# Norm sums of a streaming encoder step: GpSimd adds the squares of four row blocks, TensorE sums two blocks in place of eight

**Trace summary.** How to read it: one execution, slowest core, us unless ns; L and a number is a source line. 1 busy time by engine, 2 the same in 40 slices (tenths; PEclk the granted TensorE clock), 3 DMA queues, 4 the chain that set the end, 5 groups by cost and what they waited for, 6 DMA issues and landing times.

```text
span 2072.7 us, 38383 instructions
## 1 busy us (share of the span) xinstructions
PE 2028.5 (98%) x14285; PEld 1982.6 (96%) x14285; DVE 1169.3 (56%) x2016; ACT 691.9 (33%) x1371; POOL 711.9 (34%) x732
## 2 busy tenths in 40 slices
PE   7999999999999999999999889999999999999997
PEld 7999999999999999899988889999999999999996
DVE  6755445545666676754446554674444544666665
ACT  6333333333112134633335432343333333311112
POOL 2255555563112200322122530046555555421110
PEclk9999999999999999999999999999999999999998
DMA  7122212226322120333232623212212222622202
GB/s 254 43 85 72 93 62 75 80 79 231 121 84 83 43 73 28 108 98 99 86 97 88 189 67 106 74 63 77 79 62 83 72 93 83 233 99 101 93 0 97
DMA packets 151957, 194.62 MB, mean 94 GB/s; under 512 B 11449, under 2 KB 117465, under 8 KB 151873
## 3 DMA queue, kind: packets, MB, share of 16 engines
q1 hardware_dynamic: 144176, 173.85, 25.5%
q0 software_dynamic: 7696, 19.63, 3.0%
HBM read 142.43 MB, written 50.96 MB: 93 GB/s over the span
## 4 chain that ended last, share of the span: by engine, by line
PE 91%; DVE 3%; issue 3%; ACT 2%; DMA 1%; POOL 0%; SPq 0%; DVEq 0%; ACTq 0%; POOLq 0%
PE bank L248 29%; PE bank L249 28%; PE bank L250 28%; PE bank L2264 1%; PE bank L2283 1%; PE bank L2274 1%; PE bank L743 1%; PE bank L283 1%; DMA XIN<-in_x_prompt 1%; DVE YO L2182 1%; PE bank L2206 0%; DVE WN L2082 0%; PE bank L2364 0%; PE bank L2372 0%; PE bank L2374 0%
## 5 line engine op out<-in xcount | busy, mean ns | idle before, releaser
L1194 DVE SCALAR_TENSOR_TENSOR X<-bank,X 128x362 f32<-128x362 f32 (+1 forms) x528 | 275.1, 533 | 192.6 <-PE bank L250 192.6
L248 PE MATMUL bank<-HH,WGH 128*128 128x362 f32 (+2 forms) x808 | 264.5, 327 | 1.5 <-DVE X L2095 1.5
L250 PE MATMUL bank<-HH,WGL 128*128 128x362 f32 (+2 forms) x808 | 255.3, 316 | 0.0
L249 PE MATMUL bank<-HL,WGH 128*128 128x362 f32 (+2 forms) x808 | 255.2, 316 | 0.0
L248 PE MATMUL bank<-FC,WR 128*128 128x272 f32 x768 | 223.0, 290 | 1.0 <-issue 0.7
L250 PE MATMUL bank<-FC,WR 128*128 128x272 f32 x768 | 222.3, 289 | 0.0
L249 PE MATMUL bank<-FC,WR 128*128 128x272 f32 x768 | 221.5, 288 | 0.0
L589 DVE TENSOR_TENSOR PV<-bank,PV 128x272 f32<-128x272 f32 x280 | 122.6, 439 | 147.9 <-PE bank L250 107.7
L656 POOL TENSOR_TENSOR SA<-SA,PV 128x272 f32<-128x272 f32 x160 | 136.2, 871 | 112.9 <-DVE PV L589 109.8
L248 PEld LDWEIGHTS bank<-HH,WGH 128*128 128x128 f32 x808 | 153.1, 189 | 16.7 <-issue 13.9
L469 DVE TENSOR_TENSOR WR<-RAWU,WR 128x512 fp32r<-128x512 f32 x100 | 86.4, 864 | 131.5 <-ACT WR L464 131.5
(11 more groups left out here) (350 smaller groups left out, 5577.7 us busy)
## 6 DMA issues: line engine op xcount, KB each, us to landing
asp<-SA SPq DMA_DIRECT2D x44, 544.0 KB, 3.1
AR<-asp SPq DMA_DIRECT2D x22, 1088.0 KB, 5.0
RAWG<-in_w_gate SPq DMA_DIRECT2D x22, 1024.0 KB, 5.9
RAWU<-in_w_up SPq DMA_DIRECT2D x22, 1024.0 KB, 5.2
RAWDe<-in_w_down SPq DMA_DIRECT2D x12, 1024.0 KB, 4.9
RAW<-in_w_in SPq DMA_DIRECT2D x22, 512.0 KB, 3.7
RAWDo<-in_w_down SPq DMA_DIRECT2D x10, 1024.0 KB, 5.0
xsp<-X SPq DMA_DIRECT2D x8, 1088.0 KB, 6.9
```

The costliest lines, as they stand in the source:

```text
L248: nc.tensor.matmul(bank[:, 0:w], w_hi, rhs_hi, start=first, stop=False)
L249: nc.tensor.matmul(bank[:, 0:w], w_hi, rhs_lo, start=False, stop=False)
L250: return nc.tensor.matmul(bank[:, 0:w], w_lo, rhs_hi, start=False, stop=last)
L1194: nc.vector.scalar_tensor_tensor(out=x, in0=BANK[DOWN_BANK[i % 6]][:, 0:w], scalar=0.5, in1=x, op0=ALU.mult, op1=ALU.add).then_inc(s_.xadd, 1)
```

**Timings so far.**

- median of three runs: 2077.08 us (2073.39 to 2077.32)
- profiled execution: 2074.57 us, span 2072.7 us
- TensorE busy: 2028.5 us, 98%
- VectorE busy: 1169.3 us, 56%
- ScalarE busy: 691.9 us, 33%
- GpSimd busy: 711.9 us, 34%
- chain that ended last: TensorE 91%, VectorE 3%, issue 3%, ScalarE 2%
- granted TensorE clock, mean: 0.991
- TensorE busy from 740 to 795 us: 55.00 of 55.00 us
- TensorE busy from 1248 to 1350 us: 102.00 of 102.00 us

**Reference program.**

```python
def _rmsnorm(x, g):
    xf = x.astype(jnp.float32)
    y = xf * lax.rsqrt(jnp.mean(xf * xf, axis=-1, keepdims=True) + EPS)
    return (y * g.astype(jnp.float32)).astype(x.dtype)

def _swiglu_half(x, g, w_gate, w_up, w_down):
    h = _rmsnorm(x, g)
    return 0.5 * ((jax.nn.silu(h @ w_gate) * (h @ w_up)) @ w_down)

def _in_proj(x, g_mix, w_in, b_i, b_f):
    h = _rmsnorm(x, g_mix)
    z = h @ w_in
...
        xp = xp + _swiglu_half(xp, g_ffn1[l], w1_gate[l], w1_up[l], w1_down[l])
        dp, kp, vp, Cp, n_p, mp = _mix_prompt(xp, rows, *mix_w)
        xp = xp + dp
        xp = xp + _swiglu_half(xp, g_ffn2[l], w2_gate[l], w2_up[l], w2_down[l])
        xp = _rmsnorm(xp, g_final[l])
```

**Modification.** GpSimd now adds the squares, in place: within each half of four blocks it adds blocks 2 and 3 to blocks 0 and 1, and then block 1 to block 0. TensorE sums the two blocks that are left, one of each half. Three sums are issued at other places: the mixer's second after the last chain of the down projection (it was after the sixth of eight), its third after the projection's third chain (it was after the first), and the second FFN's fourth after the second chain (it was after the first). The first chain of the projection on a tile waits for the first low half at its start and for the second one before its fifth row block. ScalarE squares each half as before, and the number of squares, roots and reciprocals is unchanged.

```diff
--- before.py
+++ after.py
@@ -220,7 +220,7 @@
 
         s_ = named("f", "g_in u_in sc hi lo mm cp ev wsum silu mul a_out0 a_out1 "
                    "a_in0 a_in1 d_in0 d_in1 ahi alo dhi dlo dmm xadd")
-        st = named("st", "sq ss rs rc dg rb ht bhi blo whi wlo pm silu mul tv thi tlo")
+        st = named("st", "sq add ss rs rc dg rb ht bhi blo whi wlo pm silu mul tv thi tlo")
         x_out = [[sem(f"x_out{j}{kh}") for kh in range(2)] for j in range(2)]
         norm = named("n", "hi lo0 lo1")
         zin = [sem(f"z_in{s}") for s in range(4)]
@@ -277,11 +277,18 @@
             t0, w = NTILE[n]
             if n == 2:
                 pe.wait_ge(st.rs, 4 + 1)
-            for k in range(KT):
-                if k % 4 == 0:
-                    pe.wait_ge(st.sq, 9 + 2 * n + k // 4 + 1)
-                mm = nc.tensor.matmul(BANK[NORM_BANK[n]][:, 0:w], ONES[:, :], SQH[:, k, t0:t0 + w], start=(k == 0), stop=(k == KT - 1))
+            for h in range(2):
+                pe.wait_ge(st.add, 4 * n + 2 * h + 2)
+                mm = nc.tensor.matmul(BANK[NORM_BANK[n]][:, 0:w], ONES[:, :], SQH[:, 4 * h, t0:t0 + w], start=(h == 0), stop=(h == 1))
             mm.then_inc(st.ss, 1)
+
+        def norm_add(pool, n, h):
+            t0, w = NTILE[n]
+            k = 4 * h
+            pool.wait_ge(st.sq, 9 + 2 * n + h + 1)
+            nc.gpsimd.tensor_tensor(SQH[:, k:k + 2, t0:t0 + w], SQH[:, k:k + 2, t0:t0 + w], SQH[:, k + 2:k + 4, t0:t0 + w], ALU.add).then_inc(st.add, 1)
+            pool.wait_ge(st.add, 4 * n + 2 * h + 1)
+            nc.gpsimd.tensor_tensor(SQH[:, k, t0:t0 + w], SQH[:, k, t0:t0 + w], SQH[:, k + 1, t0:t0 + w], ALU.add).then_inc(st.add, 1)
 
         def norm_reciprocal(dve, n):
             dve.wait_ge(st.rs, 4 + n + 1)
@@ -302,11 +309,6 @@
             dve.wait_ge(s.hi, 2 * n + h + 1)
             nc.vector.tensor_tensor(HL[:, 4 * h:4 * h + 4, t0:t0 + w], SQ[h][:, :, 0:w], HH[:, 4 * h:4 * h + 4, t0:t0 + w].bitcast(F32),
                                     ALU.subtract).then_inc(s.lo1 if h else s.lo0, 1)
-
-        def norm_wait(engine, s, n):
-
-            engine.wait_ge(s.lo0, n + 1)
-            engine.wait_ge(s.lo1, n + 1)
 
 
 
@@ -738,10 +740,16 @@
 
         def start_sum(pe, n):
             for kh in range(2):
-                pe.wait_ge(st.sq, 15 + 2 * n + kh + 1)
-                for k in range(4):
-                    mm = nc.tensor.matmul(BANK[4 + n][:, 0:HT], ONES[:, :], SQT[:, kh, k], start=(kh == 0 and k == 0), stop=(kh == 1 and k == 3))
+                pe.wait_ge(st.add, 12 + 4 * n + 2 * kh + 2)
+                mm = nc.tensor.matmul(BANK[4 + n][:, 0:HT], ONES[:, :], SQT[:, kh, 0], start=(kh == 0), stop=(kh == 1))
             mm.then_inc(st.ss, 1)
+
+        def start_add(pool, n, kh):
+            done = 12 + 4 * n + 2 * kh
+            pool.wait_ge(st.sq, 15 + 2 * n + kh + 1)
+            nc.gpsimd.tensor_tensor(SQT[:, kh, 0:2], SQT[:, kh, 0:2], SQT[:, kh, 2:4], ALU.add).then_inc(st.add, 1)
+            pool.wait_ge(st.add, done + 1)
+            nc.gpsimd.tensor_tensor(SQT[:, kh, 0], SQT[:, kh, 0], SQT[:, kh, 1], ALU.add).then_inc(st.add, 1)
 
         def scale_row(f, n):
             return RSF[:, n // 2, n % 2 * HT:(n % 2 + 1) * HT] if f else BANK[4 + n][:, 0:HT]
@@ -887,10 +895,10 @@
 
         def start_pe_pair(pe, f):
             if f:
-                start_chain(pe, f, 0, 0, 0)
-                start_sum(pe, 3)
-                for i in range(1, 4):
+                for i in range(4):
                     start_chain(pe, f, 0, 0, i)
+                    if i == 1:
+                        start_sum(pe, 3)
             else:
                 start_chain(pe, f, 0, 0, 0, between=lambda: start_roots(pe, 1))
                 start_transpose(pe, 6)
@@ -1270,9 +1278,11 @@
 
             return (j - 4) // 4 + 1 if j % 4 == 0 else (j - j % 4) // 4 + 1 + (j % 4 == 1)
 
-        def unit_chain(pe, n, slot, bank, tiles=NTILE, k0=0, k1=KT):
+        def unit_chain(pe, n, slot, bank, tiles=NTILE, k0=0, k1=KT, second=None):
             t0, w = tiles[n]
             for k in range(k0, k1):
+                if k == 4 and second is not None:
+                    pe.wait_ge(second, n + 1)
                 mm = three_pass(bank, w, WGH[:, slot, k], WGL[:, slot, k], HH[:, k, t0:t0 + w], HL[:, k, t0:t0 + w], k == k0, k == k1 - 1)
             mm.then_inc(z.mm, 1)
 
@@ -1456,6 +1466,9 @@
             pool.dma_start(o[8][0, 0, 0:HD], a["cache_v"][0, 0, HD:P]).then_inc(m_.cout, 16)
             pool.wait_ge(s_.dlo, 22)
             nc.gpsimd.memset(RAW4[:, 1, :, :], 0.0).then_inc(z.padded, 1)
+            for n in range(3):
+                for h in range(2):
+                    norm_add(pool, n, h)
 
             flat = lambda ap: ap.rearrange("p h d -> p (h d)")
 
@@ -1592,6 +1605,9 @@
             pool.dma_start(o[9][0, 0].rearrange("h d e -> d h e"), CNS[:, :, 0:LD]).then_inc(m_.cout, 16)
             pool.dma_start(o[10][0, 0].rearrange("h d -> d h"), CNS[:, :, LD]).then_inc(m_.cout, 16)
 
+            for n in range(4):
+                for kh in range(2):
+                    start_add(pool, n, kh)
             pool.wait_ge(m_.cout, 96)
 
             up_pool(pool, 1)
@@ -2192,7 +2208,7 @@
             down_pe(pe, 0)
             pe_down(pe, 0, LAST, 0, 0)
             pe_down(pe, 0, LAST, 0, 1, between=lambda: norm_sum(pe, norm, 0), at=4)
-            pe_down(pe, 0, LAST, 0, 2, between=lambda: norm_sum(pe, norm, 1), at=5)
+            pe_down(pe, 0, LAST, 0, 2, between=lambda: norm_sum(pe, norm, 1), at=KT - 1)
 
             def head_sums(c):
 
@@ -2229,8 +2245,9 @@
                 nc.tensor.transpose(BANK[6][0:DEC, 2 * P:3 * P], KTT[:, SEQ:T], IDENT[:, :]).then_inc(vk.tr, 1)
 
             for c, (j, n) in enumerate(M1):
-                if c < 12 and c % 4 == 0:
-                    norm_wait(pe, norm, n)
+                opens = c < 12 and c % 4 == 0
+                if opens:
+                    pe.wait_ge(norm.lo0, n + 1)
                 pe.wait_ge(z.lo, j)
                 if c < 4:
                     pe.wait_ge(s_.xadd, 24 * LAST + 18 + c + 1)
@@ -2239,12 +2256,12 @@
                 else:
                     pe.wait_ge(z.sqc, NORMED.index(c - 4) + 1)
                     pe.wait_ge(z.zg, NORMED.index(c - 4) + 1)
-                unit_chain(pe, n, j % 4, BANK[c % 4])
+                unit_chain(pe, n, j % 4, BANK[c % 4], second=norm.lo1 if opens else None)
                 if c == C1 - 1:
                     gate_columns()
                 if c - 1 in NORMED:
                     head_sums(c - 1)
-                if c == 0:
+                if c == 2:
                     norm_sum(pe, norm, 2)
                 if c == VK_AFTER:
                     values_by_token()
```

**After the run.** The kernel now needs 0.66% less time.

The changed kernel takes 2061.40 us (median of four runs, 2060.84 to 2064.29) against 2076.74 us for the kernel before: the ratio is 0.9934, 95% interval 0.9918 to 0.9950, that is 15.3 us by the medians and 10 to 17 us by the interval. Faster by some 0.7%, as forecast and within the range; the time is 3.4 us above the likeliest case, 2058 us.

A forecast was written before the change was run, and what follows sets the result against it. TensorE was taken to bound the kernel where the change acts: 10.3 us saved in the mixer and 10.4 us in the second FFN, 20.7 us, less about 2 us of waits, leaves 19 us: 2058 us, range 2053 to 2066.

The forecast's parts named there:

- the likeliest case: Whole kernel: predicted time 2058 us, range 2053 to 2066; chance of faster 0.94.
- what the prediction summed: TensorE's norm sums: a quarter of passes stays; three mixer sums save 10.3 us, four FFN sums 10.4 us, together 20.7 us.
- The term that was mis-sized: TensorE's new waits at the FFN's sums, the projection's opening and a head sum: about 2 us in all.
- The step that failed: GpSimd, idle there, does a half's two additions in about 3.5 us in the mixer, 2.6 us in the FFN.
- only some 3.5 us earlier: Mixer: VectorE's chain from the first root comes some 3.5 us earlier, while TensorE arrives 6.9 us earlier.
- the strongest way to end slower: GpSimd's additions, slowed by busy VectorE, make TensorE wait over 3 us at each of seven sums: 2085 us; slower 0.02.
- Waiting for the first low half alone: Projection opening: four row blocks start on the first low half, hiding most of the gap between TensorE and VectorE.
- The head sum: After the mixer's moved third sum: ScalarE, held by the third root, may delay a head sum by 1 us.
- The allowance in the second FFN: Second FFN: up to half a microsecond of waiting each at sums 2 and 3, counted from 0.

**Why the prediction was right, and which term was too small.**

**The main cause of the gain** is what the prediction summed: TensorE had no idle time around the norms, a sum of eight blocks held it 4.59 us in the mixer and 3.46 us in the second FFN, and of the changed sums those that did not wait held it 0.94 and 0.71 us. The forecast left a quarter of each, which makes 20.7 us off the path for seven sums; by these holds it is 21.9. Changed alone, the FFN's four sums took 10.0 us off 2076.55 us (ratio 0.9953, 0.9938 to 0.9967), and the mixer's three 5.8 us (0.9975, 0.9964 to 0.9985). Together the kernel went from 2076.74 to 2061.40 us (0.9934, 0.9918 to 0.9950).

**The term that was mis-sized is the waiting.** The prediction allowed 2 us in all: half a microsecond each at the FFN's third and fourth sum, 1 us at a head sum, and next to nothing at the opening of the projection. The trace of the changed kernel has 5.5 us of new idle time on TensorE: 0.26 us in the first mixer sum, 1.48 and 1.39 us at the opening, 1.54 us at a head sum, 0.85 us in the FFN's third sum. 20.7 less 5.5 is 15.2 us; 15.3 were measured. That they agree to 0.1 us is luck: the interval of the measured gain is 10 to 17 us, the saved passes are put a little low, and the idle time leaves out part of the waits. Read from start to start in the two traces, the stretch from the first mixer sum to the third head sum takes 53.36 us in place of 58.30, and that from the FFN's first sum to its third chain 41.22 in place of 50.92: 14.6 us gained, so that 7.3 of the 21.9 us went into waits.

**The step that failed: GpSimd was priced as an engine of its own.** The prediction took the additions at GpSimd's slower rate, found them in time, and let VectorE's chain run at its old durations, "only some 3.5 us earlier" than before. It did name additions slowed by a busy VectorE as the strongest way to end slower, at over 3 us for each of the seven sums; that VectorE would be slowed by the additions it did not consider. In the trace the additions were on their own faster than estimated, 1.76 and 0.97 us for a half of the mixer where 3.5 us were allowed. But VectorE's scaling of four blocks took 3.97 us in place of 2.12 beside them, and the second low half 2.84 in place of 1.66. The first root came 3.1 us earlier and the second low half only 0.07 us earlier, at 773.63, while TensorE stood at the opening at 768.56, 6.3 us earlier than before. With the additions left out (sums over 256 of the 1024 features, the root's scale raised to match), and all else as in the changed kernel, the two VectorE operations took 2.12 and 1.67 us, the opening waited 0.21 us in place of 2.87, the waits for GpSimd were gone, and the kernel took 2057.34 us. So the collisions account for some 3.8 of the 5.5 us of idle time; from start to start the same two stretches took 5.1 us less without the additions. This run takes away the additions' own time too, but the waits for GpSimd were shorter than what VectorE had added: 0.26 us where the addition was drawn out by 0.85, and 0.85 us where two were drawn out by 1.78 together.

**Waiting for the first low half alone** at the opening, and for the second before the fifth row block, does what the prediction said: with both halves waited for at the start, the opening waited 5.14 us in one piece, 2.27 us more. It hid that much, and could not hide the rest, because the low halves came later than the forecast had them.

**The head sum** was foreseen at 1 us and waited 1.54. The cause named, the third sum's new place, is one of two, each enough alone. With the additions left out and the sum at its new place the wait was 1.53 us. With the additions and the sum moved one chain earlier it stayed at 1.25 us, since VectorE took up the third reciprocal only when the second tile's lows were done. With the sum moved earlier and no additions on GpSimd, the wait was gone.

**The allowance in the second FFN** was up to half a microsecond each at the third and fourth sum; the third waited 0.85 us. The fourth held TensorE 1.09 us in place of 0.71, so it waited 0.38 us, which the trace does not show as idle time. At the third one the additions of the half that came last took 2.21 and 1.69 us, where they take 1.35 and 0.77 us alone: the same collision, and here it is GpSimd's delay that TensorE waited for.

**What stays open** is the stretch between. The two profiled executions are 10.3 us apart, less than the 15.3 us of the medians. In them the lead over the kernel before is 4.4 us at the first attention scores (876.52 against 880.90) and 1.3 us at the first square for the second FFN (1248.32 against 1249.58). That can't be put down to the change: in the kernel with only the FFN part changed, the same square came at 1253.28, 3.7 us later than before, with the same work ahead of it. The timed runs of the mixer part alone (5.8 us) show that its gain holds to the end.

**What to carry to other kernels.**

Work moved from a full TensorE to an idle GpSimd is not free where VectorE sits on the same path: price VectorE's two-input operations beside it as waiting for the whole addition, and ask which of the two is on the path. The gain of a shorter sum is the passes that go, less whatever the engine behind it (here root, reciprocal, scaling, split) can't do earlier. A wait for operands in the order in which they are used is a cheap hedge: here it hid 2.3 us.

**What the runs showed of the hardware.**

VectorE and GpSimd seem to take turns, each for whole instructions, when VectorE reads two operands from SBUF. The low half of a weight was issued at 752.49, in the middle of an addition from 751.79 to 753.55, and ended at 754.63, 1.08 us after that addition (alone it takes 1.21 us). The next addition, issued at 753.63, ended at 755.45, 0.82 us after the low half (alone 0.97 us). The second low half shows the same with the additions around it: 770.79 to 773.63 beside 770.34 to 772.10, then 772.18 to 774.45. What VectorE reads once from SBUF was not touched: the reciprocal took 2.43 us beside an addition as without one, and three updates of X from a PSUM bank 1.35 us in both traces, and neither drew out the addition beside it (1.75 us).

The Trainium skill says so: its page "SBUF — State Buffer", section "Who interferes with whom", has VectorE and GpSimd share one pair of ports as "an exclusive lock", which a VectorE instruction with two SBUF inputs contends for with a GpSimd instruction that reads SBUF, and a VectorE instruction with at most one SBUF input does not, outside the modes that use both ports. By that rule the scaling (X and the reciprocal row, both in SBUF) and the low halves collide and the reciprocal and the updates from PSUM do not; the trace agrees, with 3.97 against 2.12 us and 2.43 against 2.43 us.
